# Hybrid decoder trunk: expert rows gathered in quarters and turned by VectorE, experts taken one of each group in turn

## The chip, the cores and the metric

One NeuronCore of a Trainium2 chip runs the whole program. The metric is the device time of one execution in microseconds, as the median of several runs. The profile is one further execution, read out by the hardware profiler.

## The reference, cut to what matters

A decoder trunk of two layers works on 512 tokens of width 1024. Each layer has a mixer (layer 0: mLSTM and differential attention; layer 1: a gated short convolution) and then a hierarchical mixture of experts. The change touches only the expert part.

```python
def hier_moe(x, w_rg, b_rg, w_re, b_re, w_gate, w_up, w_down):
    ...
    g_val, g_idx = lax.top_k(g_prob, 1)                # one of 4 groups per token
    e_val, e_idx = lax.top_k(e_sel, 2)                 # 2 of the 8 experts of that group
    ...
    for g in range(N_GROUPS):
        hg = silu(einsum('td,edf->tef', xt, w_gate[g])) * einsum('td,edf->tef', xt, w_up[g])
        y = y + einsum('tef,efd->td', hg * gates[:, g, :, None], w_down[g])
```

There are 32 experts in each layer, each with three float32 matrices of 1 MB (gate and up 1024x256, down 256x1024). The 512 tokens give 1024 pairs of a token and an expert, so a mean expert has 32 rows. Which expert has how many is known only at run time.

## The kernel before, in words

**Routing** (VectorE `route` and `place`, TensorE `rank_tile`, `place_ids`, `count_experts`; lines 609 to 650 and 1341 to 1429). For each tile of 128 tokens VectorE finds the two experts and the rank of the token among the rows of its expert (its slot). One-hot matrices of slots and experts are multiplied on TensorE, which gives for each expert and slot the row's number: `slot_tok` (which token to fetch), `slot_pair` and `slot_half` (where a result row, or half of one, goes), and `cnt_i`, the rows of each expert. `slots_ready` lets GpSimd begin.

**The expert loop** runs over 32 positions as 8 rounds of 4 (`expert_loop`; position g = 4i + b is expert g). Each engine has its own hand-written order of waits:

- SyncE (`load_experts`, lines 441 to 493) loads the three matrices of an expert into one of 4 ring slots. Gate and up of position g+4 wait until the gate and up products of g are done (`gu_done`), down of g+4 waits for the down products of g (`down_done`). The last expert has a place of its own and is loaded far ahead.
- GpSimd (`experts`, `gather_step`, lines 1910 to 1955) copies a column of `slot_tok`, reads the expert's row count, and in one of three branches (over 64 rows, over 32, else) issues one indirect DMA that fetches whole rows of 4 KB into `xg` (4 buffers), one row to a partition. In the loop it waits for the result of g (`y_ready`), issues the indirect DMA that scatters it to `pair_rows`, and then gathers for g+4.
- TensorE (`turn`, `gate_up_step`, `down_and_turn`, lines 652 to 765): products of gate and up of g (L671), then `turn` of g+1 (8 transposes of 128x128 with the identity into PSUM, L657), then the down products of g-1 (L688), then the transpose of the hidden rows of g (L678). An expert with up to 64 rows is done in a small form (128x64), one with more in a full form (128x128).
- VectorE (lines 1436 to 1482): multiplies silu by up (`hidden`, L1441), applies the norm's gain while it copies the turned rows of g+1 out of PSUM (`gathered_gain`, L1437), copies the turned hidden rows (L1446).
- ScalarE (lines 1055 to 1095): silu (L1057) and the copy of the result rows (L1062, `y_ready`).

After the loop GpSimd waits for all scatters and the rows are read back by `load_pairs`. Functions that the diff touches and their callers:

## Time and profile before

| | |
|---|---|
| median of 3 runs | 1281.02 us (1280.72 to 1281.94) |
| span of the profiled execution | 1280.6 us |
| PE busy | 1047.1 us (82%) |
| DVE / ACT / POOL busy | 451.2 / 277.0 / 242.3 us |
| read from HBM, written | 263.75 MB, 25.03 MB |
| mean rate of DMA | 215 GB/s |
| L671 PE, gate and up products, 1984 | 261.7 us busy, 34.9 us idle before |
| L657 PE, 512 transposes of gathered rows | 75.3 us busy, 35.3 us idle before |
| L1891 POOL, 64 gathers | 62.2 us busy |
| L1902 POOL, 57 scatters | 58.0 us busy |

The profiled execution's own time is its span of 1280.6 us; what lies around it is the 0.4 us by which the median of the runs exceeds it. Times below are microseconds from the span's start. "Idle before" is idle time of the engine just before a group of instructions, with what ended it. Engines are PE (TensorE), PEld (its weight load), DVE (VectorE), ACT (ScalarE), POOL (GpSimd), SP (SyncE); L671 is line 671. In the windows, PEclk is the granted clock of TensorE as a share of full speed and DMA share the mean busy share of the 16 DMA engines. A time "to landing" runs from the issue of a DMA to the last of its completion counts.

### The profile page before, as it was taken

To read this page: it belongs to the slowest core of one execution; us is meant where nothing else is said; L and a number is where in the kernel's file an instruction comes from. 1 tells how busy PE (TensorE), PEld (TensorE's weight loads), DVE (VectorE), ACT (ScalarE), POOL (GpSimd) and SP (SyncE) were. 2 spreads that over 40 slices of the span, in tenths; PEclk is the share of its full clock that TensorE was granted. 3 is DMA by queue.
4 is the path that set the end of the run, shared out by engine and by line. 5 is a ranking of instruction groups with operands and counts; after the bars stand their busy time and mean duration, and the time that the engine had idled before them with its cause. 6 is when DMAs were issued, how large, how long until landed. Compare 5 with 4: busy or idle time off the path is not lost. (4 is left out here: it accounts for less than half of the span.)

```text
span 1280.6 us, 17192 instructions
## 1 busy us (share of the span) xinstructions
PE 1047.1 (82%) x5929; PEld 706.9 (55%) x5930; DVE 451.2 (35%) x868; ACT 277.0 (22%) x423; POOL 242.3 (19%) x435
## 2 busy tenths in 40 slices
PE   2889989887895789988898289999966889987970
PEld 1789867765453445444574177775544445544540
DVE  3742366525326222222111734431352222222114
ACT  3312356543100111111112321110001111111111
POOL 2120230202000233322222200000001323332222
PEclk9999989888897899999999589999977989999895
DMA  8023302351215499999975713227053999999924
GB/s 218 1 66 96 100 3 66 132 208 55 100 47 214 178 404 402 402 399 389 403 283 158 232 50 99 89 100 288 33 230 131 394 389 398 398 406 400 350 71 197
DMA packets 101387, 274.76 MB, mean 215 GB/s; under 512 B 18570, under 2 KB 57610, under 8 KB 84940
## 3 DMA queue, kind: packets, MB, share of 16 engines
q1 hardware_dynamic: 87804, 252.19, 52.2%
q0 software_dynamic: 9856, 16.94, 3.8%
q10 hardware_dynamic: 3664, 4.76, 1.1%
q8 instruction: 43, 0.70, 0.2%
q14 instruction: 20, 0.16, 0.0%
HBM read 263.75 MB, written 25.03 MB: 226 GB/s over the span
## 5 line engine op out<-in xcount | busy, mean ns | idle before, releaser
L671 PE MATMUL ps<-ring,work 128*64 128x256 f32 (+1 forms) x1984 | 261.7, 393 | 34.9 <-DMA ring<-in_moe_w_down 24.5
L671 PEld LDWEIGHTS ps<-ring,work 128*64 128x64 f32 (+1 forms) x1984 | 168.7, 147 | 111.3 <-issue 50.4
L798 PE MATMUL ps<-hT_r,ring_r 128*128 128x512 f32 x512 | 168.3, 405 | 5.6 <-DVE work_r L1310 3.7
L688 PE MATMUL ps<-ring,work 128*64 128x512 f32 (+1 forms) x496 | 137.3, 628 | 0.7 <-issue 0.5
L1441 DVE TENSOR_TENSOR work<-work,ps 128x256 f32<-128x256 f32 x64 | 27.0, 421 | 302.0 <-ACT work L1057 302.0
L798 PE MATMUL ps<-ring_r,hT_r 128*128 128x256 f32 x640 | 118.5, 287 | 3.9 <-DVE ring_r L1316 3.6
L798 PEld LDWEIGHTS ps<-hT_r,ring_r 128*128 128x128 f32 x512 | 99.4, 194 | 31.4 <-issue 4.8
L1062 ACT ACTIVATE work<-ps 128x1024 f32<-128x1024 f32 x64 | 65.5, 1023 | 206.1 <-PE ps L688 202.9
L1902 POOL DMA_INDIRECT pair_rows<-work,half_now x57 | 58.0, 1017 | 255.3 <-issue 255.3
L657 PE MATMUL ps<-ident,work 128*128 128x128 f32 x512 | 75.3, 292 | 35.3 <-DMA work<-xn_rows,tok_now 29.2
L798 PEld LDWEIGHTS ps<-ring_r,hT_r 128*128 128x128 f32 x640 | 100.9, 194 | 4.5 <-issue 4.3
L657 PEld LDWEIGHTS ps<-ident,work 128*128 128x128 f32 x512 | 63.9, 194 | 58.7 <-issue 33.5
L1437 DVE TENSOR_TENSOR work<-ps,g_ffn 128x1024 f32<-128x1024 f32 x64 | 78.4, 1224 | 47.0 <-PE ps L657 46.6
L798 PE MATMUL ps<-ring_r,x_sb_r 128*128 128x256 f32 x320 | 91.2, 285 | 0.0
L1891 POOL DMA_INDIRECT work<-xn_rows,tok_now x64 | 62.2, 972 | 110.2 <-issue 110.2
L1057 ACT ACTIVATE work<-ps 128x256 f32<-128x256 f32 x64 | 24.5, 383 | 251.6 <-PE ps L671 251.5
L798 PE MATMUL ps<-work_r,ring_r 128*128 128x512 f32 x192 | 76.5, 399 | 0.0
L565 PE MATMUL ps<-ident,work 128*128 128x128 f32 x128 | 25.0, 359 | 52.9 <-DVE work L1287 36.6
L688 PEld LDWEIGHTS ps<-ring,work 128*64 128x64 f32 (+1 forms) x496 | 38.0, 146 | 51.8 <-issue 46.6
L1801 POOL TENSOR_SCALAR ms<-ss 128x1 f32<-128x1 f32 x20 | 6.6, 330 | 301.0 <-ACT work L1037 301.0
L798 PEld LDWEIGHTS ps<-ring_r,x_sb_r 128*128 128x128 f32 x320 | 62.0, 194 | 0.0
L579 PE MATMUL ps<-ring,work 128*128 128x512 f32 x128 | 56.0, 594 | 0.8 <-DVE work L1769 0.8
(244 smaller groups left out, 1161.4 us busy)
## 6 DMA issues: line engine op xcount, KB each, us to landing
ring<-in_moe_w_gate SPq DMA_DIRECT2D x62, 1024.0 KB, 12.2
ring<-in_moe_w_up SPq DMA_DIRECT2D x62, 1024.0 KB, 14.7
ring<-in_moe_w_down SPq DMA_DIRECT2D x62, 1024.0 KB, 14.0
ring<-in_ab_w_in SPq DMA_DIRECT2D x14, 1024.0 KB, 7.8
ring<-in_c_w_in SPq DMA_DIRECT2D x24, 512.0 KB, 6.2
work<-pair_rows SPq DMA_DIRECT2D x8, 1024.0 KB, 8.0
x_sb<-in_x SPq DMA_DIRECT2D x8, 512.0 KB, 5.5
ring<-in_ab_w_out SPq DMA_DIRECT2D x2, 2048.0 KB, 10.1
```

The costliest lines, as they stand in the source:

```text
L565: mm = pe.transpose(ps[:, k // 4, (k % 4) * P:(k % 4 + 1) * P], src[:, k, :], ident[:, :])
L579: mm = pe.matmul(ps[:, WO_BANK[t] + n, :], lhs, w[:, c % 4, n * 512:(n + 1) * 512], start=(c == 4), stop=(c == 3))
L657: mm = pe.transpose(ps[:, k // 4, (k % 4) * P:(k % 4 + 1) * P], v[:, k, :], ident[:, :])
L671: mm = pe.matmul(o.rearrange("s (g f) -> s g f", g=2), xt[:, k, 0:SMALL if small else CAP], rhs, start=(k == 0), stop=(k == KT - 1))
L688: mm = pe.matmul(o, ht[:, f * slots:(f + 1) * slots], m[:, f, n * 512:(n + 1) * 512], start=(f == 0), stop=(f == FT - 1))
L798: mm = pe.matmul(out, a, b, start=(k == 0 and n == 0), stop=(k == KT - 1 and n == 2))
L1057: act.activation(sil_v.rearrange("p (f c) -> p f c", f=FT), ps[:, bank, :].rearrange("p (f g c) -> p f g c", f=FT, g=2)[:, :, 0, :], ACT.S ...
L1062: act.activation(y_v.rearrange("p (n c) -> p n c", n=2), ps[:, bank:bank + 2, :], ACT.Copy).then_inc(out_sem, 1)
L1437: dve.tensor_tensor(dst, ps[:, 0:2, :].rearrange("p b (k s) -> p (b k) s", s=P), g, ALU.mult).then_inc(out_sem, 1)
L1441: dve.tensor_tensor(hid_v.rearrange("p (f c) -> p f c", f=FT), sil_v.rearrange("p (f c) -> p f c", f=FT), ps[:, bank, :].rearrange("p (f g ...
L1891: pool.indirect_dma_start(out=dst, out_offset=None, in_=xn_dram[layer][:, :], in_offset=bass.IndirectOffsetOnAxis(ap=tokens, axis=0), boun ...
L1902: pool.indirect_dma_start(out=pair_dram[layer].rearrange("r (n c) -> (r n) c", n=2), out_offset=bass.IndirectOffsetOnAxis(ap=halves, axis= ...
```

## The change

Gathered rows are fetched in quarters of 1 KB. One indirect DMA now takes 32 slots: partition 32q + s holds quarter q of slot s. Four such DMAs (`gather_set`) fetch 128 slots whatever the expert's count; the branches on the count are gone. In that layout a 32x32 transpose within each block of partitions gives the layout that the products need, so VectorE turns the rows itself (`turn_rows`: one transpose instruction from `xg` to `xgT`, then the gain as a multiplication in place, both in SBUF), and TensorE's `turn` is gone. VectorE does it for the first two positions ahead of the loop and then for position g+2 after it has copied the hidden rows of g. The routing makes the quarters' numbers (`slot_piece`) from a new one-hot matrix of 512 columns, tile by tile. Position (i, b) is now expert i + 8b, one of each group of 8 in turn.

```diff
+BLK = 32
+SETS = CAP // BLK
+PIECE = D // SETS
...
+        def expert_at(i, b):
+
+            return i + b * EG
+
...
-                load_matrices(layer, i * RING + b, ring[:, s, :], slot_loaded[s], down_free)
+                load_matrices(layer, expert_at(i, b), ring[:, s, :], slot_loaded[s], down_free)
...
-            def place_ids(hot_at, bank, ready):
-
-                pe.wait_ge(ready[0], ready[1])
-                for t in range(TT):
+            def place_tile(layer, t):
+
+                pe.wait_ge(slot_hot_ready, 4 * layer + t + 1)
+                for k in range(2):
+                    for j in range(SETS):
+                        mm = pe.matmul(ps[:, 4, j * 2 * NE:(j + 1) * 2 * NE], at_piece[t % 2][:, k, j, :],
+                                       id_hot[:, t, k, 0:2, :].rearrange("p i e -> p (i e)"),
+                                       start=t == 0 and k == 0 and j == 0,
+                                       stop=t == TT - 1 and k == 1 and j == SETS - 1)
+                mm.then_inc(pieces_done, 1)
+                pe.wait_ge(half_hot_ready, 4 * layer + t + 1)
...
-                turn(0, 0)
 
                 def body(i, first, last):
                     for b in range(RING):
                         gate_up_step(i, b, first)
-                        if b < RING - 1:
-                            turn(i, b + 1)
-                        elif not last:
-                            turn(i + 1, 0)
...
+                if t >= 2:
+                    dve.wait_ge(pieces_done, 4 * layer + t - 1)
                 for k in range(2):
-                    ins = dve.tensor_scalar(at_slot[:, t, k, :], iota_slot[:, :], rank[:, t, k:k + 1], None,
-                                            ALU.is_equal)
+                    ins = dve.tensor_scalar(at_piece[t % 2][:, k].rearrange("p j s -> p (j s)"), iota_piece[:, :],
+                                            rank[:, t, k:k + 1], None, ALU.is_equal)
                 ins.then_inc(slot_hot_ready, 1)
+                for k in range(2):
+                    dve.tensor_scalar(at_slot[:, t, k, :], iota_slot[:, :], rank[:, t, k:k + 1], None, ALU.is_equal)
...
-                def gain_of(i, b, early):
+                rows_before = 64 * (NE // XB) * layer
+
+                def turn_rows(i, b, early):
+
                     g = base + i * RING + b
-                    dve.wait_ge(gT_done, g + 1)
+                    rows = xg[:, b, :].rearrange("p (j c k) -> p j k c", j=SETS, k=KT)
+                    columns = xgT[:, b % 2].rearrange("p k (j s) -> p j k s", j=SETS)
+                    dve.wait_ge(xg_loaded[b], rows_before + 64 * i + 64)
                     if not (early and layer == 0):
                         dve.wait_ge(gu_done, g - 1)
-                    gathered_gain(layer, xgT[:, b % 2], xgT_ready)
+                    dve.transpose(columns, rows).then_inc(xg_turned, 1)
+                    dve.wait_ge(xg_turned, g + 1)
+                    dve.tensor_tensor(xgT[:, b % 2], xgT[:, b % 2],
+                                      g_ffn[:, layer, :].unsqueeze(2).to_broadcast([P, KT, P]),
+                                      ALU.mult).then_inc(xgT_ready, 1)
...
-                gain_of(0, 0, True)
+                for b in range(2):
+                    turn_rows(0, b, True)
 
                 def body(i, first, last):
                     for b in range(RING):
                         hidden_of(i, b, first)
-                        if b < RING - 1:
-                            gain_of(i, b + 1, first and b == 0)
+                        hidden_T_of(i, b, first)
+                        if b + 2 < RING:
+                            turn_rows(i, b + 2, False)
                         elif not last:
-                            gain_of(i + 1, 0, False)
-                        hidden_T_of(i, b, first)
+                            turn_rows(i + 1, b + 2 - RING, False)
...
+            def gather_set(layer, b, j):
+
+                pool.indirect_dma_start(
+                    out=xg[:, b, j * PIECE:(j + 1) * PIECE], out_offset=None,
+                    in_=xn_dram[layer].rearrange("r (n c) -> (r n) c", n=SETS),
+                    in_offset=bass.IndirectOffsetOnAxis(ap=piece_now[:, b, j:j + 1], axis=0),
+                    bounds_check=last_piece, oob_is_err=False).then_inc(xg_loaded[b], 16)
...
-                def gather_step(e, b):
-
-                    pool.tensor_copy(tok_now[:, b:b + 1], slot_tok[:, layer, bass.ds(e, 1)]).then_inc(tok_copied, 1)
-                    pool.wait_ge(tok_copied, base + e + 1)
+                def gather_step(i, b):
+
+                    e = expert_at(i, b)
+                    pool.tensor_copy(piece_now[:, b, :], slot_piece[:, :, bass.ds(e, 1)].rearrange(
+                        "p j o -> p (j o)")).then_inc(tok_copied, 1)
+                    pool.wait_ge(tok_copied, base + i * RING + b + 1)
                     pool.sem_inc(indirect_turn, 1)
-                    count = tokens_of(layer, e)
-                    with pool.If(count > SMALL):
-                        gather(layer, tok_now[:, b:b + 1], xg[:, b, :], xg_loaded[b])
...
+                    for j in range(SETS):
+                        gather_set(layer, b, j)
...
                         if not last:
-                            pool.wait_ge(gT_done, base + e + 1)
-                            gather_step(e + XB, b)
+                            pool.wait_ge(xg_turned, g + 1)
+                            gather_step(i + 1, b)
```

## Rows read from the trace of the kernel before

**Rows 1.** Busy time by stretch, two stretches of layer 0's experts.

```profile
core 0: us, PE busy (x) PEld busy (x) DVE busy (x) ACT busy (x) POOL busy (x), PEclk, DMA share, GB/s
...
480.00:500.00 20.00, 18.02 (x125) 9.90 (x127) 6.21 (x9) 3.84 (x5) 6.24 (x13) 1.00 1.02 406
...
662.00:670.00 8.00, 8.00 (x35) 5.66 (x34) 1.63 (x2) 0.38 (x1) 1.98 (x5) 1.00 0.44 164
```

**Rows 2.** Line 456, from 655 to 662: the last down matrix of layer 0.

```profile
L456 SPq DMA_DIRECT2D ring<-in_moe_w_down x1: 379/379/379, 658.8 to 658.8; - x1
...
DMA to landing us min/median/max: 13.5/13.5/13.5
```

**Rows 3.** Line 456, from 1200 to 1210: the last down matrix of layer 1.

```profile
L456 SPq DMA_DIRECT2D ring<-in_moe_w_down x1: 378/378/378, 1205.0 to 1205.0; - x1
...
DMA to landing us min/median/max: 16.3/16.3/16.3
```

**Rows 4.** Timeline of PE, layer 0: start, us, engine, line, operation, xcount, idle before.

```profile
423.27 5.51 PE L671 MATMUL ps<-ring,work 128*64 128x256 f32 x32 [1.77 <-DVE work L1437]
428.71 1.16 PE L657 MATMUL ps<-ident,work 128*128 128x128 f32 x8
...
436.34 1.94 PE L688 MATMUL ps<-ring,work 128*64 128x512 f32 x8
...
563.37 5.36 PE L671 MATMUL ps<-ring,work 128*64 128x256 f32 x32 [1.79 <-DMA ring<-in_moe_w_down]
...
647.41 7.07 PE L671 MATMUL ps<-ring,work 128*128 128x256 f32 x32
...
681.85 3.67 PE L671 MATMUL ps<-ring,work 128*64 128x256 f32 x32
...
686.46 3.60 PE L688 MATMUL ps<-ring,work 128*128 128x512 f32 x8
...
696.76 2.19 PE L688 MATMUL ps<-work 128*64 128x512 f32 x8 [1.01 <-ACT work L1062]
```

**Rows 5.** Timeline of PE, the end of layer 1's experts.

```profile
1225.50 3.67 PE L671 MATMUL ps<-ring,work 128*64 128x256 f32 x32
...
1230.10 3.60 PE L688 MATMUL ps<-ring,work 128*128 128x512 f32 x8
...
1240.15 1.94 PE L688 MATMUL ps<-work 128*64 128x512 f32 x8 [0.76 <-DVE work L1446]
```

**Rows 6.** The page's DMA queues: packets, MB, share of 16 engines.

```profile
q0 software_dynamic: 9856, 16.94, 3.8%
```

**Rows 7.** Timeline, layer 0: two experts' slot matrices on DVE in the routing.

```profile
406.54 0.42 DVE L1375 TENSOR_SCALAR work<-iota_slot,rank 128x128 bf16<-128x128 bf16 x2
```

**Rows 8.** Timeline: the first result, its scatter and the next gather.

```profile
438.33 1.02 ACT L1062 ACTIVATE work<-ps 128x1024 f32<-128x1024 f32 x1 [2.57 <-PE ps L688]
...
440.93 1.03 POOL L1902 DMA_INDIRECT pair_rows<-work,half_now  x1 [14.54 <-issue]
441.96 0.20 POOL L1920 COPY tok_now<-slot_tok 128x1 int32<-128x1 int32 x1
...
443.83 0.96 POOL L1891 DMA_INDIRECT work<-xn_rows,tok_now  x1 [1.67 <-issue]
...
444.93 0.18 POOL L1940 COPY pair_now<-slot_pair 128x1 int32<-128x1 int32 x1
```

**Rows 9.** Timeline: the one place where POOL issues two DMAs in a row.

```profile
3.93 1.37 POOL L1831 DMA_DIRECT2D slot_list<-empty_i  x2 [0.64 <-POOL pair_id L1828]
```

**Rows 10.** Line 1891, the gathers, from 440 to 640: time to landing.

```profile
DMA to landing us min/median/max: 5.8/6.3/8.6
```

**Rows 11.** Groups by form of DVE, 420 to 710: busy us, mean ns, idle before.

```profile
L1437 DVE TENSOR_TENSOR work<-ps,g_ffn 128x1024 f32<-128x1024 f32 x32 | 39.2, 1225 | 20.2 <-PE ps L657 19.9
```

**Rows 12.** Timeline: one POOL operation alone, and beside DVE operations with two SBUF inputs.

```profile
6.66 0.57 POOL L1802 TENSOR_TENSOR rstd<-ms,neg_half 128x1 f32<-128x1 f32 x1
...
711.62 5.14 DVE L1507 SCALAR_TENSOR_TENSOR x_sb<-work,pair_w,x_sb 128x1024 f32<-128x1024 f32 x4 [1.08 <-DMA work<-pair_rows]
...
715.77 1.44 POOL L1802 TENSOR_TENSOR rstd<-ms,neg_half 128x1 f32<-128x1 f32 x1
```

More of the change, by code:

```diff
@@ L693, in experts @@
                 base = NE * layer
-                rows_before = 16 * (NE // XB) * layer
-                def turn(i, b):
-                    g = base + i * RING + b
-                    pe.wait_ge(xg_loaded[b], rows_before + 16 * i + 16)
-                    if not (isinstance(g, int) and g == 0):
-                        pe.wait_ge(xgT_ready, g)
-                    transpose_rows(xg[:, b, :], gT_done)
                 def tokens_of(i, b):
-                    return pe.value_load(cnt_i[0:1, layer, bass.ds(i * RING + b, 1)], min_val=0, max_val=S)
+                    return pe.value_load(cnt_i[0:1, layer, bass.ds(expert_at(i, b), 1)], min_val=0, max_val=S)
                 def sized(count, step):
@@ L1400, in w_out_norm_route @@
                 place(layer, TT - 1)
-                dve.wait_ge(slots_done, 2 * layer + 1)
-                link(dve.tensor_scalar(slot_f[:, 1, :], ps[:, 4, NE:2 * NE], float(EMPTY), None, ALU.add))
-                link(dve.tensor_tensor(slot_f[:, 0, :], slot_f[:, 1, :], ps[:, 4, 0:NE], ALU.add))
-                dve.tensor_copy(slot_pair[:, layer, :], slot_f[:, 0, :])
-                slot_tokens(slot_f[:, 1, :], slot_f[:, 0, :], slot_tok[:, layer, :])
                 dve.wait_ge(count_done, layer + 1)
@@ L1517, in _ @@
             dve.memset(gate_w[:, :, H:GF], 0.0)
-            dve.memset(half_of[0:SMALL, :], 0.0)
-            dve.memset(half_of[SMALL:P, :], 1.0)
+            for n in range(2):
+                dve.memset(half_of[n * SMALL:(n + 1) * SMALL, :], float(2 * EMPTY + n))
+            for q in range(SETS):
+                dve.memset(quarter_of[q * BLK:(q + 1) * BLK, :], float(SETS * EMPTY + q))
             dve.memset(lg[:, :, 4:8], NEG)
@@ L1916, in experts @@
                     pool.wait_ge(xn_stored[b], 32 * (layer + 1))
-                def gather_step(e, b):
-                    pool.tensor_copy(tok_now[:, b:b + 1], slot_tok[:, layer, bass.ds(e, 1)]).then_inc(tok_copied, 1)
-                    pool.wait_ge(tok_copied, base + e + 1)
-                    pool.sem_inc(indirect_turn, 1)
-                    count = tokens_of(layer, e)
-                    with pool.If(count > SMALL):
-                        gather(layer, tok_now[:, b:b + 1], xg[:, b, :], xg_loaded[b])
-                    with pool.Else():
-                        with pool.If(count > TINY):
-                            gather(layer, tok_now[0:SMALL, b:b + 1], xg[0:SMALL, b, :], xg_loaded[b])
-                        with pool.Else():
-                            gather(layer, tok_now[0:TINY, b:b + 1], xg[0:TINY, b, :], xg_loaded[b])
+                def gather_step(i, b):
[3 more added lines that the diff above has]
+                    pool.wait_ge(tok_copied, base + i * RING + b + 1)
+                    pool.sem_inc(indirect_turn, 1)
+                    for j in range(SETS):
+                        gather_set(layer, b, j)
@@ L2004 @@
 LOGIT_BANK = [2, 2, 2, 5]
+HALF_COL, PAIR_COL = 0, 2 * NE
 ML_BANK = [(2, 0), (3, 0), (4, 0), (3, 384)]
```

103 lines of the change are left out of this document (62 added, 41 removed).

## The prediction

> **What bounds the kernel now.** I read the page first, then the busy time by stretch, then the landing of the last weights, then the timelines of PE and POOL. Both expert loops run with the 16 DMA engines full: from 480 to 500 their share is 1.02 at 406 GB/s, with PE busy for only 18.02 of 20 us [rows 1]. An expert brings 3.15 MB of weights and a mean of 0.26 MB of rows gathered and scattered. So the loop is bound by the transfer of weights, but not at its end. In layer 0 the last down matrix was issued at 658.8 and had landed 13.5 us later, at 672.3 [rows 2]; its products (position 30 of 0 to 31) began at 681.85 [rows 4], 9.55 us later. In layer 1 it landed at 1205.0 + 16.3 = 1221.3 [rows 3] and was used at 1225.50 [rows 5], 4.2 us later. The reason is that the experts with over 64 rows lie together in the last group: their gate and up products take 7.07 us against 3.67 and their down products 3.60 against 1.94 [rows 4]; layer 0 has five of them, at positions 25 to 29, and PE is behind the weights there. By 662 to 670 the DMA share has fallen to 0.44 [rows 1], while one matrix is still not complete until 672.3: most DMA engines are done some 8 us before the last one.
>
> **The change part by part.** All times are against the span of 1280.6 us; the runs' median is 0.4 us above it. About 0.2% (2.5 us) is what a measurement can tell from no change.
>
> *Order of the experts.* With one expert of each group in turn the heavy ones come at every fourth position, never two in a row. Four positions then cost PE three times 3.67 + 1.94 and once 7.07 + 3.60, 27.5 us, and under 30 with the transposes of hidden rows, against 4 x 8.67 = 34.7 us for their weights (8.67 us is the 234 us from the end of the first down products, 436.34 + 1.94 = 438.3, to the landing at 672.3, over 27 experts [rows 2, 4]). PE should wait for the last weights and start on them at once: -9.55 in layer 0, -4.2 in layer 1, **-13.75**. Should position 30 still be late, this is what is lost.
>
> *Turning off PE.* Eight transposes, 1.16 us an expert [rows 4], leave PE. While weights are late this is worth nothing. It counts in the tail only, from the start of position 30 to the end of the last down products: 17.1 us (681.85 to 698.95) and 16.6 us (1225.50 to 1242.09) [rows 4, 5]. One turn of 1.16 goes, and the down products in between, now of a heavy expert, 3.60, become those of a light one, 1.94: -2.82 in each layer, **-5.64**.
>
> *PE's clock.* With 1.16 us less work PE idles some 2.5 us at each expert. After an idle of 1.79 us one set of products took 5.36 us instead of 3.67 [rows 4]. I charge the tail with one such: 1.7 us a layer, **+3.4** (bounds 0 and 7).
>
> *The start.* VectorE's slot matrices of 512 columns, two for each of three tiles at the end of routing, cost by the row of 128 columns (0.42 for two [rows 7]) at least 0.4 and at most 1.2 us a tile: 1.3 to 3.5 us. Three more gathers before the first rows are complete add 3 us; the read of the count and the branches take at most 1.67 us away [rows 8], and PE's turn before VectorE's gain becomes one transpose of VectorE's, about 0.9 us less. So the first products start some 3.6 us later than 423.27. But what feeds the weights is the end of the first down products at 438.3, and between the two PE had two turns of 1.16 us [rows 4] and waited for VectorE's gain; these go. I take +1 us a layer, **+2** (bounds -1 and +4 each). At the kernel's start, four more index patterns on POOL lie before the first norm, well under the arrival of the inputs: 0.
>
> *The transfers.* Each gathered row of 4 KB becomes four pieces of 1 KB, in four DMAs. All indirect traffic takes 3.8% of the engines' span [rows 6], 48.7 us in two layers, about half of it gathers. Pieces cost nothing more at best and twice the time at worst, 12 us a layer; the bytes are the same and only 192 DMAs are added, so I take a tenth: 1.3 us a layer, **+2.6**. The pieces of a slot are spread over all partitions, where a light expert's rows lay in the lowest 32 or 64. If the engine that comes in 8 us late is late because of such rows, that shrinks. Half of the indirect bytes are gathers, so half of the 8 us is the most that is plausible, and 8 the bound; I take 2 us a layer, **-4**.
>
> *VectorE.* The gain of 1.225 us [rows 11] stays, now from SBUF, and a transpose of the same 1024 columns is added. No row shows one; I bound it by one and two times the 1.225 us and take 1.2. VectorE then has 3.3 us an expert of 8.7; even 4.5 is covered. The new wait stands in front of `hidden` of the next position: rows of g+4 must be there when the products of g+3 are done. From a result to a scatter's start are 1.58 us (439.35 to 440.93), 1.03 the scatter, 0.20 the copy, 0.9 to the first gather, 3 to the start of the fourth, 6.3 to landing [rows 8, 10], 2.4 to turn: 15.4 us. Between the result of g and the products of g+4 lie two to three positions, some 20 us at 8.67: covered, with about 4 us to spare.
>
> *GpSimd.* Its queue is the tight place. In one position: two copies 0.32 (444.79 to 445.11), 1.58, scatter 1.03, copy 0.20, about 0.9 to the first gather (1.67 less the count and branches), four gathers at 1.0 [rows 8]: **8.03 us**, up from about 5.8. That gathers follow each other without a gap I take from the one place where POOL issues two DMAs in a row: 1.37 us for both, no gap [rows 9]. If each had its own 1.67 us the sum would be some 13.8; at 0.69 each it would be 6.8. What is allowed: the gather for position 31 is issued in the 28th step, and must be turned when the gate and up products of position 30 are done, at 672.6 + 4.2 = 676.8. (676.8 - 440.4 - 15.4) / 27 = **8.18 us**. So it is hidden by 0.15 us a position, under 4 us in a whole layer.
>
> **The sum**: -13.75 - 5.64 + 3.4 + 2 + 2.6 - 4 = -15.4; 1280.6 - 15.4 + 0.4 = **1265.6 us**.
>
> **The rivals.**
>
> *GpSimd becomes the bound (slower).* Place: its queue in the loop. Each 0.1 us a position over 8.18 costs 2.7 us a layer, 5.4 in all; at 8.47 the gain of 15.4 is gone, and from there it is slower. What speaks for it: the margin is thin, and VectorE's gain, so far one input from PSUM, now has both in SBUF. Beside VectorE's operations with two SBUF inputs a POOL operation of 0.57 us took 1.44 [rows 12]. If the gain held POOL for half of its 1.225 us at each position, POOL would need 8.64: 1265.6 + 54 x 0.46 = **1290 us**; if always for all of it, 9.25: 1323 us. [...]
> [...]
>
> *The late DMA engine catches up (faster still).* If the 8 us by which one engine lags in each layer go wholly, 6 us a layer more than I took are won: **1253.6 us**. For it: the gathers of light experts lie on few partitions. Against: scatters are unchanged, and the four gathers add work.
>
> *The two meet (no change).* At 8.3 to 8.5 us a position on POOL, or if position 30 still starts late, the time is **1272 to 1283 us**. For it: the margin of 0.15 us is smaller than the error of the sum. Against: the outcomes either side of it are wider.
>
> *The reordering doesn't even out* (heavy experts in other groups too): then the 13.75 shrink but nothing is lost. The profile shows heavy positions only from 25 on, so I give it no chance of its own.
>
> **How the numbers follow.** Main forecast 0.45 (1256 to 1272), engine catches up 0.15 (1248 to 1256), no change 0.13 (1272 to 1283), POOL as the bound 0.27 (1283 to 1340, mostly under 1305). The range 1250 to 1304 leaves out a little below and some 0.14 above. Faster by over 0.2%: 0.45 + 0.15 and a little of the third, 0.62. Within: 0.10. Slower: 0.28.
>
> **What would show it.** Right: position 30's products begin within 1 us of the last landing, L657 gone from the loop, DMA share near 1 until then, PE's idle time before L671 ended by weights. POOL: four gathers in a row of about 1.0 us without gaps, a step of about 8 us. Wrong: gathers with idle time between them or over 1.2 us each, PE or VectorE waiting for rows rather than for weights, a DMA share under 0.97 in the middle of the loop, or the last weights landing later than 676 and 1225.

## The result, and the profile after

The changed kernel took 1357.04 us (median of 4 runs, 1352.77 to 1359.57), against 1280.87 us for the kernel before in the same comparison: a ratio of 1.0587 [1.0566, 1.0607]. It is slower by 76 us, outside the range of the prediction and on the other side. The profiled execution spans 1355.6 us.

I read the profile after in the same order as the one before. First the stretches of layer 0's experts, in the columns of [rows 1]:

```profile
480.00:500.00 20.00, 15.93 (x81) 10.28 (x78) 7.45 (x9) 2.81 (x4) 12.89 (x17) 0.91 0.89 342
500.00:520.00 20.00, 15.81 (x95) 7.63 (x94) 9.66 (x10) 4.22 (x6) 11.69 (x17) 0.99 0.79 295
```

The DMA share is 0.89 and 0.79 at 342 and 295 GB/s, where it was 1.02 at 406 [rows 1]. PE is less busy too (15.9 for 18.0 us), and POOL's busy time has doubled (12.89 for 6.24). So neither the transfers nor the sum of PE's work set the pace any more. The page's groups say who waits (busy us, mean ns | idle time before them and what ended it), and its issues say how long weights take to land (the last number):

```profile
L695 PE MATMUL ps<-ring,work 128*64 128x256 f32 (+1 forms) x1984 | 308.2, 442 | 69.5 <-DVE work L1458 42.1
L1926 POOL DMA_INDIRECT work<-xn_rows,piece_now x256 | 283.8, 1109 | 112.1 <-issue 60.4
L1473 DVE STREAM_TRANSPOSE work<-work 128x1024 f32<-128x1024 f32 x64 | 130.1, 2033 | 259.9 <-DMA work<-xn_rows,piece_now 259.9
L702 PE MATMUL ps<-ident,work 128*128 128x128 f32 x71 | 23.4, 346 | 109.3 <-DVE work L1453 108.3
...
ring<-in_moe_w_down SPq DMA_DIRECT2D x62, 1024.0 KB, 6.5
```

VectorE stands for 259.9 us ahead of its transposes, waiting for gathered rows. PE stands for 109.3 us ahead of the transposes of the hidden products (L702), waiting for VectorE's hidden product (L1453), which is queued behind those transposes. A down matrix now lands 6.5 us after its issue, where it took 14.0 before: the weights meet less traffic and lie ready. The rows are the late party. Where they come from is seen on the timelines of POOL, DVE, PE and ACT in one stretch:

```profile
465.35 1.04 POOL L1938 DMA_INDIRECT pair_rows<-work,half_now  x1 [1.53 <-issue]
466.40 0.19 POOL L1957 COPY piece_now<-slot_piece 128x4 int32<-128x4 int32 x1
467.38 1.05 POOL L1926 DMA_INDIRECT work<-xn_rows,piece_now  x1 [0.79 <-POOL piece_now L1957]
468.74 1.00 POOL L1926 DMA_INDIRECT work<-xn_rows,piece_now  x1 [0.31 <-issue]
470.05 1.00 POOL L1926 DMA_INDIRECT work<-xn_rows,piece_now  x1 [0.30 <-issue]
471.35 1.91 POOL L1926 DMA_INDIRECT work<-xn_rows,piece_now  x1 [0.30 <-issue]
...
475.42 1.04 POOL L1938 DMA_INDIRECT pair_rows<-work,half_now  x1 [1.84 <-issue]
...
471.17 1.22 DVE L1475 TENSOR_TENSOR work<-work,g_ffn 128x1024 f32<-128x1024 f32 x1
...
478.10 2.05 DVE L1473 STREAM_TRANSPOSE work<-work 128x1024 f32<-128x1024 f32 x1 [4.14 <-DMA work<-xn_rows,piece_now]
480.19 1.22 DVE L1475 TENSOR_TENSOR work<-work,g_ffn 128x1024 f32<-128x1024 f32 x1
481.33 0.41 DVE L1453 TENSOR_TENSOR work<-work,ps 128x256 f32<-128x256 f32 x1
...
464.34 1.89 PE L712 MATMUL ps<-ring,work 128*64 128x512 f32 x8
473.03 0.47 PE L702 MATMUL ps<-ident,work 128*128 128x128 f32 x1 [6.81 <-DVE work L1453]
474.36 5.79 PE L695 MATMUL ps<-ring,work 128*64 128x256 f32 x32 [0.86 <-DVE work L1458]
...
459.88 1.02 ACT L1072 ACTIVATE work<-ps 128x1024 f32<-128x1024 f32 x1 [1.27 <-PE ps L712]
...
488.85 1.02 ACT L1072 ACTIVATE work<-ps 128x1024 f32<-128x1024 f32 x1 [1.33 <-PE ps L712]
```

Three things are to be seen. First, POOL's step is long and nearly without a pause: from scatter to scatter 10.07 us here (465.35 to 475.42). Each gather stands 0.30 us behind the last one, so four take 5.0 us and not 4.0. Before the scatter are 1.53 us at least. Second, the fourth gather took 1.91 us where its neighbours took 1.00: VectorE's gain, with two inputs from SBUF, had started at 471.17, just ahead of it. Third, a loop is closed: the result of a position g is complete at 460.90 (459.88 + 1.02), its scatter starts at 465.35, the gathers for g+4 end at 473.26, VectorE starts to turn these rows at 478.10 and has applied the gain at 481.41. These are 20.5 us. Behind them in VectorE's order stands the hidden product of g+3 (481.33), on which PE waits, and the result of g+3 is complete at 489.87 (488.85 + 1.02). So a result leads to the one three positions on in 28.97 us, 9.7 us a position, where the prediction had 8.67 for the weights.

PE's clock adds to it. While PE stood for 6.81 us ahead of 473.03, its granted clock was 0.50:

```profile
469.00:473.00 4.00, 0.00 (x0) 0.00 (x0) 3.56 (x3) 0.00 (x0) 3.39 (x3) 0.50 1.01 404
```

The gate and up products that then began took 5.79 us (474.36), at a mean granted clock of 0.63, instead of the 3.67 of those at 460.83, where it was 1.00. Over the whole kernel the same 1984 matmuls took 308.2 us, against 261.7 before. How much of the 76 us this makes was not separated by any run.

Layer 0's last down products end at 743.39 us (698.95 before, from [rows 4]) and layer 1's at 1324.17 (1242.09, from [rows 5]), so the experts of layer 0 have lost 44 us and by the end of layer 1 it is 82. The end of the kernel gives 7 back, of which more below.

### The profile page after: what moved, and what is told of

It reads as the page before. It is cut to its first block and busy times, and to the rows that moved or that the text cites. A ratio compares the mean times of both kernels' runs of the same rounds, so it can differ in the third digit from the quotient of the medians.

```text
span 1355.6 us, 16141 instructions
## 1 busy us (share of the span) xinstructions
PE 1023.5 (76%) x5481; PEld 674.4 (50%) x5482; DVE 581.3 (43%) x941; ACT 277.0 (20%) x423; POOL 469.1 (35%) x631
## 3 DMA queue, kind: packets, MB, share of 16 engines
HBM read 284.20 MB, written 25.03 MB: 228 GB/s over the span
## 5 line engine op out<-in xcount | busy, mean ns | idle before, releaser
L695 PE MATMUL ps<-ring,work 128*64 128x256 f32 (+1 forms) x1984 | 308.2, 442 | 69.5 <-DVE work L1458 42.1
L1926 POOL DMA_INDIRECT work<-xn_rows,piece_now x256 | 283.8, 1109 | 112.1 <-issue 60.4
L695 PEld LDWEIGHTS ps<-ring,work 128*64 128x64 f32 (+1 forms) x1984 | 192.0, 168 | 173.4 <-issue 122.4
L1473 DVE STREAM_TRANSPOSE work<-work 128x1024 f32<-128x1024 f32 x64 | 130.1, 2033 | 259.9 <-DMA work<-xn_rows,piece_now 259.9
L712 PE MATMUL ps<-ring,work 128*64 128x512 f32 (+1 forms) x496 | 129.9, 595 | 0.0
L702 PE MATMUL ps<-ident,work 128*128 128x128 f32 x71 | 23.4, 346 | 109.3 <-DVE work L1453 108.3
L702 PEld LDWEIGHTS ps<-ident,work 128*128 128x128 f32 x71 | 9.9, 148 | 159.0 <-issue 159.0
L1475 DVE TENSOR_TENSOR work<-work,g_ffn 128x1024 f32<-128x1024 f32 x64 | 78.4, 1226 | 2.2
L712 PEld LDWEIGHTS ps<-ring,work 128*64 128x64 f32 (+1 forms) x496 | 40.9, 143 | 53.6 <-issue 46.6
L579 PE MATMUL ps<-ident,work 128*128 128x128 f32 x128 | 24.4, 352 | 51.5 <-DVE work L1297 35.3
L1326 DVE TENSOR_TENSOR ring_r<-ring,ring_r 128x2048 fp32r<-128x2048 f32 (+1 forms) x16 | 45.0, 2820 | 28.9 <-ACT ring_r L1132 28.9
```

Of the source, the lines that this page charges most:

```text
L579: mm = pe.transpose(ps[:, k // 4, (k % 4) * P:(k % 4 + 1) * P], src[:, k, :], ident[:, :])
L695: mm = pe.matmul(o.rearrange("s (g f) -> s g f", g=2), xt[:, k, 0:SMALL if small else CAP], rhs, start=(k == 0), stop=(k == KT - 1))
L702: mm = pe.transpose(ps[:, bank, f * P:(f + 1) * P], hd[:, f * P:(f + 1) * P], ident[:, :])
L712: mm = pe.matmul(o, ht[:, f * slots:(f + 1) * slots], m[:, f, n * 512:(n + 1) * 512], start=(f == 0), stop=(f == FT - 1))
L1326: dve.tensor_tensor(low, w, high, ALU.subtract).then_inc(w_split, 1)
L1473: dve.transpose(columns, rows).then_inc(xg_turned, 1)
```

## The experiments

Times are medians; ratios are to the kernel before in the same comparison. Where gathers or the gain are left out, the numbers that reach layer 1's routing differ, so counts of heavy experts differ a little there.

**The old order in the changed kernel.**

```diff
         def expert_at(i, b):
-            return i + b * EG
+            return i * RING + b
```

> The changed kernel with the experts in their old order (position g is expert g). Theory A, GpSimd's queue paces the loop (a step of about 10 us in both layers, four gathers with 0.3 us between them): order hardly matters, 1340 to 1370 us, against 1357 for the changed kernel. Theory B, the new order hurts: most of the 76 us comes back, under 1310. The forecast's term for the order, 14 us, would show only where PE is late for weights, which it no longer is.

1351.33 us (1349.67 to 1356.07), ratio 1.0561 [1.0533, 1.0588]. The loss is there in either order, so the new order isn't its cause. By the medians it costs some 6 us in this kernel, but the two kernels' times overlap (1349.67 to 1356.07 and 1352.77 to 1359.57).

**Two of four gathers.**

```diff
-                    for j in range(SETS):
+                    for j in range(2):
                         gather_set(layer, b, j)
```

> The changed kernel with two of the four gathers of each expert left out (slots 64 to 127 are not fetched, so the rows past 64 of heavy experts are stale). All of VectorE's and TensorE's work stays. Theory A, GpSimd's queue: a step falls by 2.6 us from about 10 to 7.4, under the 8.2 that the weights leave, so the weights bound again: 1262 to 1285 us. Theory C, VectorE's transposes (2.03 us each) and its wait for rows ahead of the hidden product are the cause: the work of VectorE is the same, the time stays over 1330.

This leaves out the fetching of slots 64 and up. 1300.8 us (1295.38 to 1302.39), ratio 1.0159 [1.0137, 1.0181]. Two gathers are worth 56 us; but what is left lies above the 1285 us at most that theory A allowed, and far below the 1330 of theory C. POOL's light steps take 6.3 us now, and at every third or fourth position it stands, its queue empty, until a result comes; here for 10.54 us:

```profile
493.92 1.03 POOL L1938 DMA_INDIRECT pair_rows<-work,half_now  x1 [10.54 <-issue]
```

**No gain on VectorE.**

```diff
-                    dve.transpose(columns, rows).then_inc(xg_turned, 1)
-                    dve.wait_ge(xg_turned, g + 1)
-                    dve.tensor_tensor(xgT[:, b % 2], xgT[:, b % 2],
-                                      g_ffn[:, layer, :].unsqueeze(2).to_broadcast([P, KT, P]),
-                                      ALU.mult).then_inc(xgT_ready, 1)
+                    dve.transpose(columns, rows).then_inc(xgT_ready, 1)
```

> The changed kernel with the multiplication by the norm's gain left out (the rows are turned and used as they are; outputs and the routing of layer 1 differ). If that operation with two SBUF inputs holds GpSimd's gathers: no gather over 1.2 us any more (now up to 2.05), a step shorter by 0.4 to 0.9 us, and with 1.2 us less on VectorE 1295 to 1330 us. If it doesn't hold them: gathers of 1.7 to 2 us stay, and the time is 1340 to 1355.

The multiplication with the norm's gain is left out. 1330.07 us (1321.87 to 1337.72), ratio 1.0362 [1.0329, 1.0395]. That is at the upper edge of the range for a gain that holds the gathers. No gather took over 1.2 us any more. With the gain it was 41 of 256, and every one of these had started while a gain was running. The mean fell from 1109 ns to

```profile
L1922 POOL DMA_INDIRECT work<-xn_rows,piece_now x256 | 259.4, 1013 | 112.3 <-issue 60.3 <-POOL piece_now L1953 50.8 <-ACT work L1072 1.2
```

So it is the gain that holds them, for 24 us in all. The edit also takes 1.22 us out of the closed loop; the 27 us hold both. At most positions the step is now 8.8 to 8.9 us. That is its floor: the time that POOL's own work takes when nothing makes it wait.

**The new order in the kernel before.** (`expert_at` as in the change; nothing else.)

> The kernel before with nothing but the new order of experts (position (i, b) is expert i + 8b). Forecast's terms for the order: PE starts on the last weights at once, -13.75 us, and the down products in the tail are light ones, -3.3: 1262 to 1268 us if right. If the last DMA engine lags more when heavy experts are spread, or PE's clock falls, 1270 to 1280. If the order is worth nothing, 1281.

1288.25 us (1284.55 to 1289.83), ratio 1.0051 [1.0031, 1.0071]. The order alone costs 7 us where I had -13.75 for it. PE's timeline from one heavy expert to the next, and POOL's between them:

```profile
479.14 7.07 PE L675 MATMUL ps<-ring,work 128*128 128x256 f32 x32
...
493.86 3.60 PE L692 MATMUL ps<-ring,work 128*128 128x512 f32 x8
...
511.51 1.85 PE L661 MATMUL ps<-ident,work 128*128 128x128 f32 x8 [3.53 <-DMA work<-xn_rows,tok_now]
...
516.25 7.07 PE L675 MATMUL ps<-ring,work 128*128 128x256 f32 x32
...
500.13 1.01 POOL L1901 DMA_INDIRECT pair_rows<-work,pair_now  x1 [4.19 <-issue]
...
502.82 1.04 POOL L1895 DMA_INDIRECT work<-xn_rows,tok_now  x1 [1.49 <-issue]
```

A period of four positions is 37.1 us (479.14 to 516.25), 9.3 each where the weights need 8.67. The heavy expert's down products end at 497.46, its scatter starts at 500.13, and only behind it are the rows of the next heavy expert asked for, at 502.82; PE stands for them until 511.51. This suggested the next three.

**The gather ahead of the wait for the result.** In the kernel before, in either order, and in the changed one (there `xg_turned` for `gT_done`):

```diff
+                        if not last:
+                            pool.wait_ge(gT_done, g + 1)
+                            gather_step(i + 1, b)
                         pool.wait_ge(y_ready, g + 1)
...
-                        if not last:
-                            pool.wait_ge(gT_done, g + 1)
-                            gather_step(i + 1, b)
```

> The kernel before in the new order of experts, with the gather for position g+4 issued as soon as PE has turned the rows of g, ahead of the wait for the result of g and of its scatter. Theory A (the new order alone lost time because the rows of the next heavy expert are asked for only after the result of the last one is scattered: a closed loop of some 37 us for four positions): the loop opens, every position takes about 8.7 us, heavy steps of 12 and 10 us on GpSimd go, and the time is 1263 to 1273 us. Theory B (the heavy expert holds the weights' slots too long, whatever the gathers do): 1283 to 1290 us, still no better than the order alone (1288).

1277.14 us (1274.66 to 1280.31), ratio 0.9963 [0.9948, 0.9979]. The loop is open: PE's wait for rows ahead of its turns fell from 57.7 us to 6.4, and it waits for weights instead.

```profile
L675 PE MATMUL ps<-ring,work 128*64 128x256 f32 (+1 forms) x1984 | 266.5, 398 | 56.4 <-DMA ring<-in_moe_w_down 48.1 <-DVE work L1450 3.5 <-DVE work L1441 3.0
L661 PE MATMUL ps<-ident,work 128*128 128x128 f32 x512 | 74.8, 290 | 12.4 <-DMA work<-xn_rows,tok_now 6.4 <-issue 6.0
```

The time is 4 us above the range of theory A and well below that of B: right in its mechanism, too hopeful in size.

> The changed kernel with nothing but the four gathers for g+4 moved ahead of the wait for the result of g. Theory A (two causes: GpSimd's queue of 8.85 us and 0.36 us of held gathers at each step, plus the closed loop through the heavy expert): steps of 8.9 to 9.5 us everywhere, those of 10 to 14 us at every fourth position go, 1320 to 1335 us. Theory B (the loop from result to next rows is nearly all of it, the queue has room): 1290 us or less. Theory C (only the queue counts): 1350 to 1357 us as before the move.

1265.44 us (1264.18 to 1268.44), ratio 0.9862 [0.983, 0.9894]. This is the change with one block moved by a few lines: 92 us less than with the gathers behind the scatter, in the range of theory B, and faster than both kernels. My theory A fell, by which POOL's queue had a floor of 8.85 us wherever the gathers stand. Its timeline shows why:

```profile
473.72 0.18 POOL L1957 COPY piece_now<-slot_piece 128x4 int32 x1
474.70 1.05 POOL L1926 DMA_INDIRECT work<-xn_rows,piece_now  x1 [0.80 <-POOL piece_now L1957]
476.06 1.01 POOL L1926 DMA_INDIRECT work<-xn_rows,piece_now  x1 [0.31 <-issue]
477.37 0.99 POOL L1926 DMA_INDIRECT work<-xn_rows,piece_now  x1 [0.30 <-issue]
478.67 1.00 POOL L1926 DMA_INDIRECT work<-xn_rows,piece_now  x1 [0.30 <-issue]
479.97 1.02 POOL L1938 DMA_INDIRECT pair_rows<-work,half_now  x1 [0.31 <-issue]
...
487.58 1.33 POOL L1938 DMA_INDIRECT pair_rows<-work,half_now  x1 [0.30 <-issue]
```

The scatter follows the gathers by 0.31 us, not 1.53, and the step is 7.5 to 7.6 us where POOL waits for nothing (8.3 to 8.4 on average over the first 27 steps of a layer). So the 1.53 us aren't the scatter's own: after the index copies the sequencer waits for them, reads the count and branches, and here it does so while the gathers run. The move therefore did two things at once, and the transfers are full again:

```profile
500.00:520.00 20.00, 18.97 (x111) 10.96 (x110) 8.91 (x10) 3.96 (x6) 14.68 (x18) 1.00 1.02 396
```

> The kernel before, experts in their old order, with the gather for position g+4 issued ahead of the wait for the result of g. Theory A (its loop is bound by the weights except in the last group, where five heavy experts follow each other at 11.4 us each, of which the closed loop is a part): 1272 to 1280 us. Theory B (that group is bound by PE's own work): 1279 to 1282 us, no difference.

1284.65 us (1280.22 to 1286.39), ratio 1.0018 [1.0, 1.0035]: no difference that the bound of 0.2% can tell, though above both ranges. The old order gained nothing. That speaks for theory B, and PE is busy without a break among its heavy experts (8.00 of 8.00 us, [rows 1]).

**Two of four gathers in the old order.** The edits of the first two runs together.

> The changed kernel with experts in the old order and two of the four gathers (slots 64 and up aren't fetched). Theory A (GpSimd's queue is all that the turning by VectorE costs, and the new order the rest of what two gathers left, 1301): GpSimd's step falls to 6.3 us and the weights bound again, 1270 to 1285 us. Theory B (VectorE's transposes of 2.03 us and the wait for rows ahead of the hidden product cost by themselves): 1290 to 1300 us.

Slots 64 and up are again not fetched. 1292.07 us (1290.2 to 1296.38), ratio 1.0085 [1.0057, 1.0112]. It is in theory B's range: POOL's queue isn't all, for at 6.3 us a light step it has room, and the time is still 11 us above the kernel before. But it isn't VectorE's work by itself either, which the fast version above has in full; what is left is the closed loop, with VectorE's transposes as a part of its length. This is concluded by exclusion.

**What of the 92 us is the floor of the step, and what the loop?** The first edit keeps the gathers early, but puts the scatter's index copies behind them; the second leaves the gathers late, but takes the copies for the next position ahead of them.

```diff
+                        if not last:
+                            pool.wait_ge(xg_turned, g + 1)
+                            gather_step(i + 1, b)
                         pool.tensor_copy(half_now[:, b:b + 1], slot_half[:, bass.ds(e, 1)])
                         pool.tensor_copy(pair_now[:, b:b + 1], slot_pair[:, bass.ds(e, 1)]).then_inc(
                             pair_copied, 1)
                         pool.wait_ge(y_ready, g + 1)
```

> The changed kernel with the gathers early, but the two index copies of the scatter put behind them, so that the wait for these copies holds GpSimd's sequencer again and its step has the old floor of 8.85 us while the loop from result to next rows is open. Theory A (the closed loop was the loss and the floor doesn't matter): 1264 to 1275 us. Theory B (the floor matters: at 8.85 to 9.2 us it is above the 8.2 to 8.3 us that the weights allow): 1295 to 1325 us.

1316.19 us (1313.05 to 1317.5), ratio 1.0267 [1.0248, 1.0286]. The gap before the scatter is back with an open loop. The step is 9.03 us here and 9.3 to 9.4 us on average over the first 27 steps of a layer:

```profile
486.39 1.03 POOL L1938 DMA_INDIRECT pair_rows<-work,half_now  x1 [1.61 <-issue]
...
495.42 1.03 POOL L1938 DMA_INDIRECT pair_rows<-work,half_now  x1 [1.59 <-issue]
```

So the floor matters (theory B).

```diff
-                        pool.tensor_copy(half_now[:, b:b + 1], slot_half[:, bass.ds(e, 1)])
-                        pool.tensor_copy(pair_now[:, b:b + 1], slot_pair[:, bass.ds(e, 1)]).then_inc(
-                            pair_copied, 1)
                         pool.wait_ge(y_ready, g + 1)
...
+                        if b < RING - 1:
+                            scatter_index(i, b + 1)
+                        elif not last:
+                            scatter_index(i + 1, 0)
                         if not last:
                             pool.wait_ge(xg_turned, g + 1)
```

`scatter_index` holds the two copies that were removed above it; the first position's run ahead of the loop.

> The changed kernel with its gathers where they are, behind the scatter, but the two index copies of the next scatter put ahead of them, so that the read of the count and the branch pass while the gathers run. The floor of the step falls from 8.85 to 7.6 us, the loop from result to next rows stays closed. Theory A (two losses that add: 51 us for the floor, 1316 to 1265, and 41 us for the loop, 1357 to 1316): 1300 to 1312 us. Theory B (with the loop closed the floor is hidden behind it): 1340 us or more. Theory C (the floor is all): 1265 to 1275 us.

1342.16 us (1337.88 to 1345.53), ratio 1.0491 [1.0458, 1.0524]. It is in theory B's range of 1340 us or more, where theory A had 1300 to 1312. POOL now has steps of 7.54 us (488.72 to 496.26), and then waits for a result that VectorE and PE, themselves waiting for rows, deliver late:

```profile
480.44 1.03 POOL L1938 DMA_INDIRECT pair_rows<-work,half_now  x1 [3.53 <-issue]
...
488.72 1.03 POOL L1938 DMA_INDIRECT pair_rows<-work,half_now  x1 [0.30 <-issue]
...
496.26 1.03 POOL L1938 DMA_INDIRECT pair_rows<-work,half_now  x1 [0.30 <-issue]
...
494.26 2.01 DVE L1473 STREAM_TRANSPOSE work<-work 128x1024 f32<-128x1024 f32 x1 [9.69 <-DMA work<-xn_rows,piece_now]
```

The steps from 480.44 on are 8.28, 7.54 and 15.86 us. One in three is long, as fits a loop that closes over three positions.

The four cases together, in us:

| | gathers behind the scatter (loop closed) | gathers ahead of the result (loop open) |
|---|---|---|
| floor of the step 8.85 us | 1357 | 1316 |
| floor 7.5 us | 1342 | 1265 |

They don't add. With the loop closed the lower floor is worth 15 us, with the loop open 51; opening the loop is worth 41 at the high floor and 77 at the low one. Each of the two holds the kernel when the other is gone.

**The queue without VectorE's turning.** The kernel before, with three spare gathers behind each of its own, of 128 indices and 64 bytes each, that nothing reads:

```diff
                             gather(layer, tok_now[0:TINY, b:b + 1], xg[0:TINY, b, :], xg_loaded[b])
+                    for j in range(3):
+                        pool.indirect_dma_start(
+                            out=spare[:, j, :], out_offset=None,
+                            in_=xn_dram[layer].rearrange("r (n c) -> (r n) c", n=64),
+                            in_offset=bass.IndirectOffsetOnAxis(ap=tok_now[:, b:b + 1], axis=0),
+                            bounds_check=last_token, oob_is_err=False).then_inc(spare_loaded, 16)
```

> The kernel before with three more indirect gathers behind each of its own (128 indices of 64 bytes each into a spare tile that nothing reads), so that GpSimd's queue carries as many as in the changed kernel and nothing else changes. Theory A (three more DMAs in GpSimd's program order, between one scatter and the next, are what the change costs): each adds 1.0 us and a gap of 0.30 us, the step rises from some 5.8 to 9.7 us, and the time to 1330 to 1355 us. Theory B (the loss comes from VectorE's transposes and the wait for rows that moved from PE to VectorE): no more than 1295 us.

> The same three spare gathers, but all four of a step issued ahead of the wait for the result of g. Theory A (they hurt because they stand in the loop from result to scatter to next rows, and because the queue idles before the scatter): the loop is open, the step is near 8.3 us and the time 1270 to 1290 us. Theory B (the queue's sum of work alone is too long, wherever the gathers stand): within 15 us of the same kernel with the gathers late. Either way the closing drain of GpSimd, 11.1 us in every kernel with 128 indirect DMAs and 2.2 us in those with 320, should be 2.2 us here if the count of indirect DMAs sets it.

1457.91 us (1455.41 to 1459.45), ratio 1.1378 [1.1359, 1.1397], and 1453.89 us (1448.31 to 1461.29), ratio 1.1369 [1.1336, 1.1401]. These two tell nothing about the question, though the second lies within the 15 us of its theory B: all spare gathers shared one tile, each step waited for the landing of the last, and POOL stood 106.0 us for that in the first of them. With four tiles in turn, so that POOL never waits for the landing of a spare gather, once with the gathers late and once early:

> The kernel before with three spare gathers behind each of its own, this time into four spare tiles, so that none waits for the landing of the last (in the run with one tile GpSimd waited 106 us for that, which is what made it 1458 us). GpSimd's queue alone is lengthened: step from 5.8 to 9.7 us, PE still turns the rows. Theory A (the queue explains the loss without VectorE's turning): 1345 to 1375 us, as long as the changed kernel or longer. Theory B (the queue is a minor part): no more than 1310 us.

1360.69 us (1360.15 to 1361.5), ratio 1.0626 [1.0604, 1.0648], in the range of theory A; most steps are 9.6 to 10.2 us:

```profile
483.59 1.03 POOL L1904 DMA_INDIRECT pair_rows<-work,half_now  x1 [1.60 <-issue]
...
486.58 0.96 POOL L1893 DMA_INDIRECT work<-xn_rows,tok_now  x1 [1.77 <-issue]
487.85 1.02 POOL L1934 DMA_INDIRECT spare<-xn_rows,tok_now  x1 [0.31 <-issue]
489.18 1.00 POOL L1934 DMA_INDIRECT spare<-xn_rows,tok_now  x1 [0.30 <-issue]
490.49 1.00 POOL L1934 DMA_INDIRECT spare<-xn_rows,tok_now  x1 [0.30 <-issue]
...
493.65 1.03 POOL L1904 DMA_INDIRECT pair_rows<-work,half_now  x1 [1.86 <-issue]
```

> The same, with the gathers of a step issued ahead of the wait for the result of g. The sequencer's read and branch before the scatter then pass beside the gathers; the branches of the size of the gather stay. Step 8.3 to 8.7 us, the loop open. Theory A: 1285 to 1310 us, some 55 to 80 us less than with the gathers late. Theory B (the order of the queue is of no account, only its sum): within 20 us of the late one.

1296.37 us (1294.69 to 1299.43), ratio 1.0133 [1.0108, 1.0158], in theory A's range, with most steps of 8.3 to 8.8 us. So 80 us of loss come about with PE still turning the rows, by three more DMAs in POOL's program order; 64 of them go when the queue's order is changed. The nearly even steps of the late version say that POOL's own step is the bound there and not a wait for a result. The pair therefore shows what the step costs, and not what the closed loop does.

**The old order with early gathers.** The changed kernel with both edits, the old order and the early gathers.

> The changed kernel with the gathers early and the experts in their old order. Theory A (with the loop open the new order gives what it gave the kernel before with early gathers, 1284.7 to 1277.1): 1270 to 1276 us. Theory B (the order gives nothing, all comes from turning on VectorE): 1263 to 1268 us.

1275.56 us (1271.07 to 1276.99), ratio 0.9962 [0.9948, 0.9976], as theory A had it. In this kernel, once rows are on time, the new order is worth 10 us, and in the kernel before 7.5 (1284.65 to 1277.14). With late gathers it cost 7 and 6.

## Why the prediction was wrong, by its own steps

*What bounds the kernel* was read rightly for the kernel before: full transfers in the middle, PE behind at the end. In the version with early gathers the transfers are the bound again, and PE is no longer behind at the end, as its first gate and up products of position 30 show in layer 0 and in layer 1:

```profile
678.79 5.36 PE L695 MATMUL ps<-ring,work 128*64 128x256 f32 x32 [2.03 <-DMA ring<-in_moe_w_down]
...
1219.75 3.67 PE L695 MATMUL ps<-ring,work 128*64 128x256 f32 x32 [1.31 <-DMA ring<-in_moe_w_down]
```

*GpSimd, the step that failed.* It put a position at 8.03 us and found it hidden by 0.15 us. Most of its terms held: 1.53 us before the scatter (1.58 taken), 1.04, 0.19, 0.79 (0.9 taken), gathers of 1.05 and 1.00. What was missing are three gaps of 0.30 us between gathers. I had taken "no gap" from [rows 9], a row of two plain DMAs merged into one of 1.37 us, which can't show a gap; the floor was 8.85 us. On top came gathers held by the gain, 24 us in 64 steps, so 0.38 a step. The price that the prediction set on this, 5.4 us for each 0.1 us over 8.18, was of the right size: at the 9.3 to 9.4 us of the run with an open loop and the old floor it gives 1326 to 1331 us, and 1316 was measured. It holds only for an open loop.

*VectorE, the second step that failed.* "Covered, with about 4 us to spare" compared 15.4 us from result to turned rows with 20 us from the result of g to the products of g+4. Both numbers were off. VectorE turns the rows of g+4 ahead of the hidden product of g+3. In the stretch shown PE's gate and up products of g+1 end some 2.8 us before the result of g is complete (458.1 and 460.90), and those of g+3 two positions later, so the room is 2 x 8.67 - 2.8 = 14.5 us, less than even my own 15.4. And the way took 20.5 us: the result waited for POOL (4.45 us to the scatter's start, 1.58 taken), the gathers had gaps and one was held, and turn and gain took 3.3 us for 2.4 (a transpose is 2.03 us by the profile, I took 1.2 between 1.225 and 2.45). The bound was right, the point in it was too low. The prediction saw the wait and counted it once, from the wrong end; it did not see that it closes a loop, in which late rows make a late result and this the next late rows. Putting the hidden product of g+3 ahead of the turning, which would give the rows more room, was not tried.

*Order of the experts, -13.75.* The sign depends on the same loop. In the kernel before it was +7 with late gathers and -7.5 with early ones; in the changed kernel some +6, not clear of noise, and -10. What failed was "four positions cost PE 27.5 us and under 30": the sum of PE's work, where the chain through the heavy expert's result, scatter and gather takes 37.1 us.

*Start, +2.* The first gate and up products begin at 426.97, 3.7 us later than before (3.6 foreseen). The first down products end at 440.23, 2.0 us later than the 438.3 before, where 1 was taken for a layer.

*Turning off PE, PE's clock and the transfers* were not tested by the changed kernel, in which nothing waits for weights; the version with early gathers shows them. From the start of position 30 to the end of the last down products it takes 16.0 us in layer 0 and 14.4 in layer 1, 17.1 and 16.6 before. The 1.7 us for the clock came in layer 0 (5.36 us at 678.79, granted clock 0.68) and not in layer 1 (3.67 us at 1219.75, granted clock 1.00). But PE's clock was counted in the tail alone, and the gate and up products of the whole version take 287.8 us, against 261.7, at a mean granted clock of 0.901 over the span, against 0.921. The indirect traffic takes 4.1% of the span for 3.8%, some 3 us, near the 2.6 taken. The -4 for the late DMA engine no run isolates.

*The rivals.* "GpSimd becomes the bound" named the right place, with 0.27, but 1357 us lies above even its range of 1283 to 1340. Its prices were 1290 us with the gain holding POOL for half of its time and 1323 if always for all of it. The hold was real and smaller; the gaps between gathers and the closed loop, which it didn't contain, made the rest. What spoke for the hold was a POOL operation of 0.57 us that took 1.44 beside VectorE's operations with two SBUF inputs [rows 12], and the traces show the same for gathers. In the changed kernel 45 gathers started while the gain, with both inputs from SBUF, was running: 41 of them took over 1.2 us, up to 2.05. In the kernel before, whose gain has one input from PSUM, 20 gathers started while it was running, and none took over 1.04 us. A gather that had started first was not held: the one at 480.13, 0.06 us ahead of the gain at 480.19, took 1.00 us, and none of the 40 during which the gain started took over 1.06. The trace shows no hold the other way: no gain took over 1.25 us, though some 50 started while an indirect DMA was being issued.

```profile
480.13 1.00 POOL L1926 DMA_INDIRECT work<-xn_rows,piece_now  x1 [0.30 <-issue]
```

*Signs named in advance.* "Gathers with idle time between them or over 1.2 us each, PE or VectorE waiting for rows rather than for weights, a DMA share under 0.97" all came, and so did last weights that landed later than 676 (706.5 in layer 0).

That the change with early gathers took 1265.4 us, near the 1265.6 forecast, confirms less than it seems. Its layer 0 ends 4.2 us earlier than before and its layer 1 7.9 us earlier (1234.15 for 1242.09), where the terms wanted twice that. PE does start at once on the last weights, within 0.5 us in both layers, as the order's term had it. But these weights land at 678.4 in layer 0 (issued at 659.8, 18.6 us to landing) and at 1219.3 in layer 1 (1201.4, 17.9 us), 6.1 us later and 2.0 us earlier than before, where the sum moved them by the start's 1 us a layer and the transfers' 1.3 alone. What moved them is not shown, beyond 1.9 us of the later start in layer 0 (first down products end at 440.09). The other 6.5 us of the gain come from the end of the kernel, which no term held.

## What to carry to other kernels

A queue's step must be set against the loop that it stands in: from a result through scatter, gather and landing to the next use of the same buffer, counted at the point where the first engine blocks, and not only against the mean pace. Work that depends on a buffer being free, and not on the result, goes ahead of the wait for the result; here that one move was worth 92 us, of which a part came from letting the sequencer's read of the count and its branch pass while DMAs were being issued (0.31 us before the scatter instead of 1.53). A cost of zero taken from a merged row is no measurement.

## What the runs showed of the hardware

- An indirect gather took POOL 1.0 us, with 0.30 us of gap behind another, with few indices or 128 much alike: a mean of 0.97 us in the kernel before (32, 64 or 128 indices), 1.00 for the spare gathers and 1.01 for those of the run without the gain (128 each).
- A gather that started while VectorE multiplied with two SBUF inputs took up to 2.05 us (41 of 45 over 1.2); the 40 that had started first took 1.06 at most.
- VectorE's transpose of 128x1024 fp32 in 32x32 blocks takes 2.03 us, longer than the 1.16 us in which PE turned the same rows [rows 4].
- The end of the program differs. The last output is issued at 1271.2 before and at 1352.6 after and lands 2.6 us after its issue:

```profile
L550 SPq DMA_DIRECT2D out_dram<-work x4: 332/342/350, 1261.2 to 1271.2; - x4
```

```profile
L564 SPq DMA_DIRECT2D out_dram<-work x4: 332/341/351, 1342.6 to 1352.6; - x4
```

The span ends 9.4 us after the issue before, and 3.0 us after it in the changed kernel. In the records of the trace GpSimd's closing drain lasts 11.1 us in the kernel before, 2.2 us in the changed one, 7.9 us with two gathers. The number of indirect DMAs alone doesn't set it, against my expectation: with three spare ones, as many as after, it was 8.6 to 9.0. What sets it is left open.
- Reads of HBM rose from 263.75 to 284.20 MB though the DMAs moved the same 274.8 MB; the fast version has the same 284.20. Whether this costs time no run shows.
